# Latent attention of the sample: pair ends in thirds, another opening, and turns placed in slots of their own

## What was changed

A turn is no longer issued right before the products of the turn ahead of it: a table gives the slot behind which each of a group's five turns and its evacuation are issued. The fresh slot and its rotary key share one turn with a tile of their own. The search's count product has a slot and a semaphore of its own. The pair end is cut into three parts on every engine, its slots are fixed, and the maximum over a group is taken with the group. In the opening the loads are on two queues, VectorE does what needs no load first, half of the weights' copy goes to ScalarE, and the first turn waits for less. ScalarE takes one half of the conversion to the lower bits.

```diff
+    LTF = sb("LTF", [P, 2 * P])
...
-    CUT, EARLY = 64, 112
-    HALVES = (slice(0, CUT), slice(CUT, NSL))
+    THIRDS = (slice(0, 43), slice(43, 86), slice(86, NSL))
...
-    COUNT_AT = (1, 3, 6, 8, 11, 13)
+    COUNT_AT = (2, 5, 7, 10, 11, 14)
...
+    use_at = {(pr, ch, k): u for u, (pr, ch, k, _) in enumerate(uses)}
+    turns = {}
+    for pr in range(NP2):
+        for ch in range(8):
+            for k, x in ((1, 0), (2, 3), (3, 5 if ch == 7 else 6), (-1, 8 if ch == 7 else 9)):
+                turns[(pr, ch, x)] = use_at[(pr, ch, k)]
+            turns[(pr, ch, 11 if ch == 7 else 12)] = use_at[(pr, ch + 1, 0)]
+        if pr + 1 < NP2:
+            turns[(pr, 7, 14)] = use_at[(pr + 1, 0, 0)]
...
 # TensorE
+            def between(pr, ch, tau):
+                cg = 9 * pr + ch
+                if tau == (2 if ch < 8 else 0):
+                    count_product(cg - 1)
+                if pr and ch == 0 and tau == 3:
+                    ropes_product(cg - 1)
+                if pr and ch == 2 and tau == 1:
+                    ropes_product(cg - 1)
+                if tau == 13 and not (pr and ch == 1):
+                    ropes_product(cg)
+                if pr and ch == 1:
+                    if tau in (7, 10, 13):
+                        values(pr - 1, (7, 10, 13).index(tau))
+                if pr and ch == 2 and tau == 9:
+                    fold(pr - 1)
...
+            def values(pr, x):
+                if x == 0:
+                    pe.wait_ge(s_add, min(9 * pr + 10, NCG))
+                pe.wait_ge(s_ex, 6 * pr + 2 * (x + 1))
+                for k in range(THIRDS[x].start, THIRDS[x].stop):
+                    j = k % 4
+                    m = pe.matmul(pO[32 * j:32 * j + 16, :], P16[:, k, :], latents(pr, k), start=(k < 4), stop=(k + 4 >= NSL))
+                if x == 2:
+                    m.then_inc(s_pv, 1)
...
-            for u in range(len(uses)):
-                turn(u + 1)
-                if not fresh_ropes(u):
-                    products(u)
-                if fresh_ropes(u - 1):
-                    products(u - 1)
-                for pr, step in finishing(u, (7, 9)):
-                    finish(pr, step)
+            pe.wait_ge(s_qt, 4)
+            for cg in range(NCG):
+                pr, ch = divmod(cg, 9)
+                for tau in range(slots_in(cg)):
+                    product(cg, tau)
+                    between(pr, ch, tau)
+                    if (pr, ch, tau) in turns:
+                        turn(turns[(pr, ch, tau)])
...
 # ScalarE
+            for a in range(4):
+                act.dma_start(qr4[:, :, a, :], qsrc[:, :, NOPE:QK]).then_inc(s_inr, 16)
             for j in range(NSEL):
+                if j == 4:
+                    act.wait_ge(s_pp, 1)
+                    act.activation(WT[:, 4:8, :], pK[1][0:64, 0:512].rearrange("p (h c) -> p h c", h=4), ACT.Copy).then_inc(s_wt, 1)
                 count(0, j)
...
+                    if 8 * pr + ch == 15 and ch < 8 and tau in COUNT_AT:
+                        upper_part(COUNT_AT.index(tau))
+                    if pr and ch == 1 and tau in (4, 7, 10):
+                        exps(pr - 1, (4, 7, 10).index(tau))
+                    if (pr, ch, tau) in turns:
+                        evac(turns[(pr, ch, tau)])
...
 # VectorE
+                    if ch < 8:
+                        link(dve.tensor_reduce(mc[:, ch, :], num[:, sl, :].rearrange("p s h -> p h s"), AX.X, ALU.max))
...
+            def finishing(pr, ch, tau):
+                if ch == 0 and tau == 6:
+                    largest(pr - 1)
+                if ch == 0 and tau in (11, 13, 14):
+                    subtract(pr - 1, (11, 13, 14).index(tau))
+                if ch == 1 and tau in (6, 9, 12):
+                    sum_part(pr - 1, (6, 9, 12).index(tau))
+                if ch == 1 and tau == 13:
+                    take_sums(pr - 1)
+                if ch == 2 and tau == 9:
+                    folded(pr - 1)
```

More of the change, by code:

```diff
@@ L1829, in sample_mla @@
         for ch in range(9):
-            for k in range(4 if ch < 8 else 1):
+            for k in (0, 1, 2, 3, -1) if ch < 8 else (0,):
                 uses.append((pr, ch, k, 4 if ch < 8 else 1))
                 kn0.append(nk)
[L1833 to L1836, removed]
+                nk += uses[-1][3] if k >= 0 else 0
+    ring = [u for u, use in enumerate(uses) if use[1] < 8]
+    for u, use in enumerate(uses):
+        r = ring.index(u) if use[1] < 8 else None
+        buf.append(r % 3 if use[1] < 8 else None)
+        last_in.append(ring[r - 3] if use[1] < 8 and r >= 3 else u - len(uses) // NP2 if use[1] == 8 and use[0] else None)
+    use_at = {(pr, ch, k): u for u, (pr, ch, k, _) in enumerate(uses)}
[7 more added lines that the diff above has]
+            turns[(pr, 7, 14)] = use_at[(pr + 1, 0, 0)]
     NCG = 9 * NP2
@@ L1932, in chunk @@
                                         in_offset=bass.IndirectOffsetOnAxis(ap=idx[:, pr, j:j + 1], axis=0)).then_inc(s_l[j], 16)
-            for j in range(8):
+            pool.wait_ge(s_idx, 1)
+            chunk(0, 0)
+            for i in range(2):
+                pool.memset(LF[i][:, :], 0.0).then_inc(s_zi, 1)
+                pool.memset(KF[i][:, :], 0.0).then_inc(s_zi, 1)
+            pool.wait_ge(s_zi, 4)
+            pool.sem_inc(s_z, 1)
+            chunk(0, 1)
+            pool.memset(zero[:, :], 0.0).then_inc(s_zr, 1)
+            pool.memset(P16[:, :, :], 0.0).then_inc(s_zi, 1)
+            for j in range(2, 8):
                 chunk(0, j)
@@ L1950, in _ @@
             I8 = c("ident")[0:NS, 0:NS]
[L1951 to L1955, removed]
+            pe.wait_ge(s_inw, 16)
             for h in range(H):
@@ L1958, in _ @@
             m.then_inc(s_pp, 1)
+            pe.wait_ge(s_inr, 64)
+            pe.wait_ge(s_qt, 1)
+            for h in range(H):
+                pe.transpose(pT[0:64, h * NS:(h + 1) * NS], qs[:, h, 0:NOPE], I8)
+                m = pe.transpose(pT[:, 64 + h * NS:64 + (h + 1) * NS], qr4[:, h, :, :].rearrange("b a r -> b (a r)"), I8)
+            m.then_inc(s_pp, 1)
             pe.wait_ge(s_qt, 2)
+            pe.wait_ge(s_wt, 1)
             for h in range(H):
@@ L1984, in turn, with ropes_product @@
+                if ch == 8:
+                    m = pe.transpose(pT[0:ROPE, P:2 * P], KF[pr % 2][:, :], c("ident"))
                 m.then_inc(s_T, 1)
[L1986 to L1989, removed]
+            def ropes_product(cg):
+                pr, ch = divmod(cg, 9)
                 N = pN[:, 0:256].rearrange("p (s w) -> p s w", w=16)
[L1991 to L2006, removed]
-                else:
[L2008 to L2031, removed]
@@ L2033, in fresh_ropes @@
[L2033 to L2046 removed]
+                pe.wait_ge(s_ev, use_at[(pr, ch, -1 if ch < 8 else 0)] + 1)
@@ new lines, in ropes_product, with product @@
+                m.then_inc(s_rr, 1)
+            def product(cg, tau):
+                pr, ch = divmod(cg, 9)
+                u = use_at[(pr, ch, tau // 4)]
+                kn = kn0[u] + tau % 4
+                key = LT[buf[u]][:, (tau % 4) * P:(tau % 4 + 1) * P] if ch < 8 else LTF[:, 0:P]
+                if tau % 4 == 0:
+                    pe.wait_ge(s_ev, u + 1)
+                z = base(tau)
+                if kn >= 3:
+                    pe.wait_ge(s_sq, kn - 2)
+                pe.matmul(pK[kn % 3][:, 512 + z:512 + z + HK], key, Wkv[:, 4:8, 0:NOPE], start=True, stop=True)
+                if kn in need_pick:
+                    pe.wait_ge(s_nc, need_pick[kn])
+                pe.matmul(pK[kn % 3][:, z:z + HK + 16], key, WA[:, pr, :], start=True, stop=True).then_inc(s_KN, 1)
@@ new lines, in count_product @@
+            def count_product(cg):
+                pr, ch = divmod(cg, 9)
+                if cg >= 0 and ch < 8 and 8 * pr + ch < 31:
+                    pe.wait_ge(s_sc, 8 * pr + ch + 2)
+                    pe.matmul(pC, upper_half(c("same_half")), upper_half(dcnt[:, :]), start=True, stop=True).then_inc(s_cc, 1)
+            def values(pr, x):
[7 more added lines that the diff above has]
+                    m.then_inc(s_pv, 1)
@@ new lines, in fold @@
+            def fold(pr):
+                pe.wait_ge(s_tot, pr + 1)
+                pe.wait_ge(s_on, 2 * pr + 1)
+                pe.wait_ge(s_add, min(9 * pr + 11, NCG))
+                pe.matmul(pD, c("ones"), sums[:, :, :].rearrange("p a h -> p (a h)"), start=True, stop=True)
+                pe.matmul(pF, o4[:, :], c("fold16"), start=True, stop=True).then_inc(s_ot, 1)
+            pe.wait_ge(s_qt, 3)
+            turn(0)
+            pe.wait_ge(s_qt, 4)
+            for cg in range(NCG):
+                pr, ch = divmod(cg, 9)
+                for tau in range(slots_in(cg)):
[3 more added lines that the diff above has]
+                        turn(turns[(pr, ch, tau)])
@@ L2047, in _ @@
+            ropes_product(NCG - 1)
+            for x in range(3):
+                values(NP2 - 1, x)
+            fold(NP2 - 1)
```

(124 more changed lines are left out.)

142 lines of the change are left out of this document (52 added, 90 removed).

## What the kernel has to compute

```python
def mla_keys(c_kv, w_uk, g_kn):
    return rms_norm(jnp.einsum('...c,chd->...hd', c_kv, w_uk), g_kn)

def mla_attend(q_nope, q_rope, k_nope, k_rope, c_kv, key_pos, q_pos, w_uv):
    s = (jnp.einsum('qhd,shd->hqs', q_nope, k_nope).astype(jnp.float32)
         + jnp.einsum('qhr,sr->hqs', q_rope, k_rope).astype(jnp.float32)) * MLA_SCALE
    s = jnp.where((key_pos[None, :] <= q_pos[:, None])[None], s, -jnp.inf)
    p = jax.nn.softmax(s, axis=-1).astype(c_kv.dtype)
    o_lat = jnp.einsum('hqs,sc->qhc', p, c_kv)
    return jnp.einsum('qhc,chv->qhv', o_lat, w_uv).reshape(q_nope.shape[0], MLA_OUT)

    def mla_seq(args):
        qn, qr, cn, krn, pages = args
        lat = jnp.concatenate([past_rows(cache_lat, pages), cn], axis=0)
        kr = jnp.concatenate([past_rows(cache_kr, pages), krn], axis=0)
        return mla_attend(qn, qr, mla_keys(lat, w_uk, g_mla_kn), kr, lat, key_pos, q_pos, w_uv)
```

## The kernel as it stood

| what | value |
|---|---|
| time, median of 3 | 2729.9 us (2724.29 to 2731.63) |
| the profiled execution: time, span | 2727.51 us, 2725.7 us |
| TensorE, VectorE, ScalarE busy, share of the span | 90%, 55%, 40% |
| key products (L2014, L2017), 516 slots | 316.6 + 328.1 us |
| first turn; first product; last output copy of the stage | 594.6; 597.4; 1281.1 us |
| TensorE's waits from 595 to 1250 us | 16.6 us for evacuations, 12.3 for squares, 9.0 for the copy of the values, 7.7 for the search's count |

### Profiler output for the unedited kernel

One profiled execution on the slowest core, in us unless ns is written; L12 is line 12 of the kernel. 1 busy time (PEld: TensorE's weight loads), 2 busy tenths in 40 slices (PEclk: granted clock), 3 DMA queues, 4 the chain that ended last, 5 costly groups with the idle time before them and its releaser, 6 DMA issues. The chain is left out here.

```text
span 2725.7 us, 45733 instructions
## 1 busy us (share of the span) xinstructions
PE 2451.1 (90%) x15326; PEld 1399.1 (51%) x15326; DVE 1497.6 (55%) x3819; ACT 1083.0 (40%) x2335; POOL 334.3 (12%) x389
## 2 busy tenths in 40 slices
PE   6999996979989899897888989999699999999968
PEld 2444442558878678785566654435233333333323
DVE  1556645658878868786788858377111111111146
ACT  1223212659878778785555531121011111111110
POOL 0000001110010010000132203111011100111135
PEclk9999998979999999998899999999899999999988
DMA  9123159522148021312311047423999999989858
GB/s 352 41 77 82 44 170 302 209 86 78 59 149 295 24 94 59 94 39 70 115 28 29 11 148 238 155 78 124 400 345 367 392 387 422 388 364 386 326 221 303
DMA packets 198340, 514.57 MB, mean 189 GB/s; under 512 B 24649, under 2 KB 107915, under 8 KB 166552
## 3 DMA queue, kind: packets, MB, share of 16 engines
q1 hardware_dynamic: 148336, 328.62, 33.2%
q0 software_dynamic: 27488, 122.89, 12.4%
q10 hardware_dynamic: 22352, 60.97, 5.8%
HBM read 743.11 MB, written 94.90 MB: 307 GB/s over the span
## 5 line engine op out<-in xcount | busy, mean ns | idle before, releaser
L3277 PE MATMUL routed_ex_pG<-dispatch_exWG,routed_ex_XT 128*64 128x512 f32 (+1 forms) x1792 | 398.8, 599 | 20.8 <-DMA routed_ex_WG<-in_w_e_gu 17.5
L2308 DVE TENSOR_REDUCE ssqc<-SQ 128x8 f32<-128x512 f32 x516 | 346.2, 683 | 116.4 <-ACT SQ L2109 101.7
L2017 PE MATMUL eK<-WA,LT 128*128 128x272 f32 x1032 | 328.1, 400 | 0.0
L2014 PE MATMUL eK<-dWkv,LT 128*128 128x256 f32 x1032 | 316.6, 389 | 12.7 <-ACT SQ L2109 12.3
L2109 ACT ACTIVATE SQ<-eK 128x512 f32<-128x512 f32 x516 | 292.5, 603 | 56.8 <-PE eK L2017 39.7
L3372 DVE TENSOR_TENSOR routed_ex_sg<-routed_ex_sg,routed_ex_pG 128x256 f32<-128x256 f32 x56 | 23.6, 422 | 476.9 <-ACT routed_ex_sg L3328 476.9
L3277 PEld LDWEIGHTS routed_ex_pG<-dispatch_exWG,routed_ex_XT 128*64 128x64 f32 (+1 forms) x1792 | 113.0, 124 | 299.3 <-issue 299.3
L2017 PEld LDWEIGHTS eK<-WA,LT 128*128 128x128 f32 x1032 | 200.8, 195 | 29.2 <-DVE numc L2307 0.5
L2014 PEld LDWEIGHTS eK<-dWkv,LT 128*128 128x128 f32 x1032 | 190.1, 196 | 48.4 <-ACT SQ L2109 17.4
L3298 PE MATMUL routed_ex_pY<-routed_ex_WD,routed_ex_AT 128*32 128x512 f32 (+1 forms) x1344 | 204.2, 596 | 0.6 <-DMA routed_ex_WD<-in_w_e_down 0.5
L3277 PE MATMUL routed_ex_pG<-routed_ex_WG,routed_ex_XT 128*32 128x512 f32 x896 | 201.8, 602 | 0.0
(11 more groups left out here) (629 smaller groups left out, 3877.4 us busy)
## 6 DMA issues: line engine op xcount, KB each, us to landing
dispatch_exWG<-in_w_e_gu SPq DMA_DIRECT2D x216, 1024.0 KB
routed_ex_WD<-in_w_e_down SPq DMA_DIRECT2D x168, 1024.0 KB, 27.5
routed_ex_WG<-in_w_e_gu SPq DMA_DIRECT2D x108, 1024.0 KB
s_yblk<-routed_ex_Y ACTq DMA_DIRECT2D x56, 512.0 KB
s_yblk<-zrows SPq DMA_DIRECT2D x20, 1024.0 KB, 14.0
ada_Win<-in_w_ada ACTq DMA_DIRECT2D x8, 2048.0 KB
ada_Wada<-in_w_ada SPq DMA_DIRECT2D x8, 1024.0 KB, 11.3
dispatch_exWG<-in_w_e_gu SPq DMA_DIRECT2D x4, 2048.0 KB, 10.6
```

Of the source, the lines that this page charges most:

```text
L2014: pe.matmul(pK[kn % 3][:, 512 + z:512 + z + HK], key, Wkv[:, 4:8, 0:NOPE], start=True, stop=True)
L2017: pe.matmul(pK[kn % 3][:, z:z + HK + 16], key, WA[:, pr, :], start=True, stop=True).then_inc(s_KN, 1)
L2308: dve.tensor_reduce(ssqc[cg % 2][:, n - 1 - tau, :], SQ[kn % 4].rearrange("p (h d) -> p h d", h=H), AX.X, ALU.add).then_inc(s_red, 1)
L3277: m = pe.matmul(pG[u][r, :], XT[u][:, k, r], WG[v][:, k, :], start=(k == 0), stop=(k == KD - 1))
```

## Expected

TensorE was taken to bound the sample's latent attention. Pair ends 27, opening 7 and last pair's end 1.5 us sum to 35.5 us saved, giving 2695 us, range 2678 to 2717.

## On the chip

Faster: a run takes 1.8% less time than it did.

The changed kernel takes 2679.07 us (median of 4, 2677.69 to 2682.43) against 2730.77 us before (2724.29 to 2735.48): ratio 0.9821, 95% interval 0.9802 to 0.9841, so 51.7 us less. The profiled execution took 2682.43 us with a span of 2680.5 us.

A forecast was written before the change was run, and what follows sets the result against it.

The forecast's parts named there:

- TensorE bounds the stage: Sample's latent attention: TensorE was taken as the bound, busy 138.64 of 142 us in the undisturbed stretch from 600 to 742 us.
- The steady groups: Groups in the undisturbed stretch of the sample's latent attention, some 17.75 us each: they should hardly move.
- Stalls and half-clock work at the pair ends: Pair ends: some 14 of the extra 24 us are stalls and half-clock work; 9 come back, three times, 27 us.
- The thirds make the room: Pair ends: exponentials, subtraction, sums and values cut in thirds with slots between, in the forecast of 27 us.
- The opening: Before the first product: page numbers, masks and counts precede the wait, the weights' copy is shared; 7 us won.
- The last pair's end: End of the last pair, which has less to hide behind: thirds give 1 to 2 us.
- The later stages: Stages that wait on the sample's latent attention: they should keep their times.
- The rival: ScalarE, tied to fixed slots, costs 32 groups 1.5 us more each: 48 us against 35.5, giving 2742 us; slower: 0.05.

## Review

### Why the prediction was right in its direction and low in its size

The main cause is the order of work inside the sample's loop of key products. It has two parts of about equal size. One is where TensorE's turns (the transposes of four slots at a time), the search's count product and ScalarE's counts stand; the other is where the steps of a pair's end stand. With the first put back the kernel took 2694.1 us instead of 2679.1, with the second put back 2697.4, with both 2719.3, against 2730.8 before. The loop went from 613.8 to 629.6, 630.0 and 654.3 us, and the kernel before had 658.1. Some 8 us more are the opening's; that is read from the traces alone, as no run put the opening back.

The forecast was 2695 us with a range of 2678 to 2717. The 2679.07 us lie 1 us inside its low end, so that the range held was partly luck: the gain was 51.7 us where 35.5 were forecast. Step by step:

- **TensorE bounds the stage, so what counts is its idle time: right.** Over the loop the idle time fell from 45.7 to 17.3 us, while VectorE's busy time even rose from 520.4 to 528.3 us and ScalarE's from 538.0 to 542.3.

- **The steady groups (16 slots with no pair end in them) should hardly move: wrong, and this is the step that failed.** It was read from TensorE's busy share of 138.64 of 142 us, and the 3.4 us that were left in some eight groups were passed over. They were a wait of 0.48 us in nearly every group: at the group's end two turns stood with only a rotary and a count product between them, and the second waited for the evacuation of the first. TensorE in the kernel before:

```profile
651.20 0.60 PE L1983 MATMUL eT<-K,LC 128*128 128x128 f32 x4
651.64 1.00 PE L1998 MATMUL eN<-QR,LT 128*128 128x64 f32 x8
652.48 0.17 PE L2005 MATMUL eN<-dcnt,K 128*128 128x4 bf16 x1
653.12 0.66 PE L1983 MATMUL eT<-K,LC 128*128 128x128 f32 x4 [0.48 <-ACT LT L2082]
```

  A group went from 17.98 us (not the 17.75 that 142 / 8 gives) to 17.44, in 18 of them 9.7 us. With the turns, the count product and the counts put back the group took 17.97 again, with the same wait.

- **Stalls and half-clock work at the pair ends give 9 us each, 27 us in all: right, with one term left out.** The groups with the values of the pair before and the ones behind them gave 29.9 us (24.4 + 5.5), 10.0 for each of three ends. The slot of the fresh page gave 6.7 us more; the forecast had page and fold as some 2 us of work that stays. The groups at a pair's border lost 2.0, so that all of it is 34.6 us. The stalls named were there: with the pair end at its old slots TensorE waited three times 2.6 us for the evacuation behind the exponentials and three times, 3.7 us at the longest, for the copy of the values' result. About half of the 29.9 us, 14.7, is matmul time, most of which had been spent at the low clock. In the kernel before the wait of 3.37 us for squares was followed by a stretch at a granted clock of 0.51, that of 3.01 us for the copy by 6.5 us at 0.50, which is 1.2 GHz instead of 2.4:

```profile
1120.80:1124.00 3.20, 3.20 (x10) 2.52 (x9) 2.89 (x9) 2.56 (x6) 0.00 (x0) 0.51 0.00 0
...
1141.40:1143.20 1.80, 1.73 (x8) 1.76 (x9) 0.00 (x0) 0.00 (x0) 0.00 (x0) 0.50 1.03 340
1143.20:1147.90 4.70, 4.70 (x16) 3.99 (x17) 0.68 (x1) 1.19 (x2) 0.00 (x0) 0.50 1.03 357
1147.90:1152.00 4.10, 3.73 (x18) 2.83 (x18) 0.93 (x3) 3.62 (x7) 0.00 (x0) 0.97 1.04 284
```

  These are windows of the kernel before, columns as in the table of windows: length, busy us by engine, clock, DMA. The Trainium skill, "TensorE: Matmul & The Clock Gate", in its part on the clock gate, says that "the default state is throttled, and activity releases the throttle". The trace agrees: the matmuls run on from 1141.47 us, at first at a granted clock of 0.50, and in the window from 1147.9 us it is 0.97.

- **The thirds make the room: wrong as a reason.** With the exponentials, the sums and the values' products each in one piece, but at the last of the new slots, the kernel took 2682.7 us, the loop 614.5 against 613.8, and the groups with the values 27.0 us. What costs is where the pieces stand. In the kernel before ScalarE's load of the exponential table and the exponentials take 3.9 us in one piece behind slot 3, right ahead of an evacuation and of squares:

```profile
1114.45 1.28 ACT L2097 ACT_TABLE_LOAD   x1
1115.74 2.60 ACT L2097 ACTIVATE P<-num 64x512 f32<-64x512 f32 x4
1118.36 0.60 ACT L2082 ACTIVATE LT<-eT 128x512 f32<-128x512 f32 x1
```

  These are lines of ScalarE's timeline before the change. Which of the slots that the change moved at a pair's end is worth how much was not taken apart. The Trainium skill, "ScalarE: Activation LUTs", under what a table load costs, gives 1283 ns for the load; the trace has 1.28 us.

- **The opening gives 7 us: right.** It gave 8.4 us, 22.9 to 14.5 us from the first load to the first product. In all nine traces with the new opening it took 14.2 to 15.6 us.

- **The last pair's end gives 1 to 2 us: right.** It gave 1.0 us, 25.9 to 24.9.

- **The later stages keep their times: right as far as one can see.** They took 4.2 us more in the one pair of traces, and what follows the last key product varies by 7 us among kernels with the same code there.

- **The rival, 1.5 us more per group from ScalarE tied to slots: it did not happen, but it was not idle.** With the turns and the count product at the old places and the counts at the new slots a steady group took 18.48 us instead of 17.97. There the longest count stood one square ahead of the evacuation that the second turn waited for. Slots cost time where they do not fit the turns, and the change had moved both.

The profiled executions give the terms: 9.7 us for the steady groups instead of none, 34.6 for the pair ends instead of 27, 8.4 for the opening instead of 7 and 1.0 for the last end instead of 1.5, together the 53.7 us by which the stage became shorter, against 35.5 forecast and 51.7 between the medians.

### What to carry to other kernels

A bounding engine that is busy for 97% can still hold a wait of the same length in every round: look at one round in the timeline before taking it as full. Where two steps share one buffer, put work of the bounding engine between them, and place a long piece of a helper engine by its distance to what reads it; whether it is cut matters less. Keep single waits of the bounding TensorE short, since in these traces a wait of about 3 us was mostly paid for a second time at half clock. Undo changes in pairs as well as alone: two parts that cost 16 us each cost 40 together, of which some 8 are a surplus that is likely but not clear of the scatter.

### What the runs showed of the hardware that was not expected

Waits of nearly one length had different prices. Take TensorE's waits behind the exponentials and for the values' copy at the three pair ends of three kernels, 18 waits of 2.64 to 3.83 us. Behind 13 of them TensorE ran at half clock, at once or within 1.5 us, and behind five it did not:

| kernel | waits behind the exponentials | waits for the values' copy |
|---|---|---|
| before | 3.37, 3.38, 3.37: half behind all | 3.01 three times: half behind all |
| pair end put back | 2.64, 2.64, 2.65: full behind all | 3.30 full, 3.30 half, 3.65 half |
| turns, counts and pair end put back | 3.83 three times: half behind all | 2.71 half, 2.72 full, 3.07 half |

With the pair end put back, one wait of 3.30 us was followed by a rotary product of 1.94 us and the other by one of 1.08 us. Length alone does not decide, then: a wait of 2.71 us had a stretch at a granted clock of 0.50 behind it, and one of 3.30 us had 1.00. Put back alone, the two parts of the change added 14.8 and 11.8 us of idle time and 1.1 and 4.5 us to the matmuls' own time, put back together 27.3 and 13.2. As the half clock falls on some waits and not on others of the same length, part of that difference may be chance.

A pause of over 7 us in the key products did not lower the clock where TensorE filled it with the values' small products; this is the window of such a pair end, with all in whole pieces at the new slots:

```profile
764.00:785.00 21.00, 19.14 (x318) 16.63 (x318) 15.61 (x40) 16.39 (x32) 2.96 (x4) 1.00 0.11 27
```
